# A decoder layer in one kernel: a twentieth home for the experts' weights, a new order in the output product, and another way to seed the last sums

## The chip, the cores and the metric

The kernel runs on one core of a Trainium2 chip. The core has TensorE (PE in the profile; PEld is its weight load), VectorE (DVE), ScalarE (ACT), GpSimd (POOL) and SyncE (SP), which here issues the DMAs. They are ordered among themselves by semaphores alone. The metric is the device time of one execution in microseconds (us), the median of several. Before the change it is 561.03 us, the median of three runs from 559.46 to 561.70.

## The reference

256 tokens with 1024 features pass one layer of a decoder. First a mixer of three branches (gated delta rule, stick-breaking attention, a gated linear recurrence), whose results are raised to 1024 features, weighed by gates, summed and multiplied by `w_out`; then a layer norm; then a mixture of 16 experts, of which a router picks two for each token; then a second layer norm.

```python
def hybrid_mixer(...):
    ...
    gates = jax.nn.sigmoid((x @ w_merge + b_merge)...)
    merged = gates[0] * (y_a @ w_up_dn) + gates[1] * (y_b @ w_up_sb) + gates[2] * (y_c @ w_up_lru)
    return merged @ w_out

x = layer_norm(alpha * x + mix, ln1_g, ln1_b)
# grouped_moe: best group of 4 experts, then its top 2, gate = their softmax scores normalised
h = silu(x @ w1[e]) * (x @ w3[e])
y = sum over e of (h * gate[e]) @ w2[e]
x = layer_norm(alpha * x + y, ln2_g, ln2_b)
```

All is float32. The weights of the 16 experts are 3 x 2 MiB each, 96 MiB in all, and every expert is computed.

## The kernel before

**Dense part.** The projections are computed unit by unit, 1 MiB of weights each. Float32 products are made of three products of the faster float32r kind: ScalarE rounds the weights to a high part (`split_hi`, L653), GpSimd subtracts it from the raw weights to get the low part (`split_lo`, L620, four pieces of 512 columns for a unit), and TensorE adds high x high, high x low (L980) and low x high (L991). Beside these units run the recurrences and the attention.

**The output product** (`merged @ w_out`) has four weight units, OUT0 to OUT0+3: two halves of the features (`kh`) by two halves of the columns (`n`). For each `kh`, each block of 128 tokens `c` and each `n`, TensorE makes eight products with the high weights (L1270), then four with the low ones (L1279), and goes on to the next. So the first token block wants the low part of OUT0+1 right behind its own high products. Between the quarters of the second `kh` stand the transposes of the finished sums (L948) and the router products (L1251).

**Between the two stages.** VectorE makes the residual sum x1 (in `dn[2:4]`), the statistics, the normalised tokens `xhat` (in `xin`), the softmax and the ranks up to the mask of chosen experts (L1768). TensorE meanwhile runs 16 dummy products (`keep_running`, L1297), then multiplies the mask by a triangle of ones (L1302 to L1305, semaphore `pos_psum`), which gives each token its slot in its expert, and runs four more dummies. VectorE turns positions into a 0/1 matrix (`pick_set`, L1773), and TensorE gathers the tokens with it (L1313); ScalarE reads the gather into `xgT` (L902), and the first expert product may start. VectorE splits `xhat` into two parts for the gather (`x1_split`, L1717), then seeds PSUM banks 0 to 3 with alpha x (xhat x ln_g + ln_b) (L1801, L1807, semaphore `seeded`), onto which the experts' results are scattered later (L1371). L1801 reads `xhat` with a stride. The seeds are waited for at the second pair of experts.

**Experts.** They go in eight pairs. A pair has w1, w3 and w2, each in two halves and for two experts, so 12 halves of 1 MiB, 96 in all. The matmuls of both experts of a pair (64 slots each) run side by side in the array (L1346). Halves go round through `PLACES` = 19 homes in SBUF: half k lies in home k mod 19. The first 19 homes become free one by one as the dense part ends; SP waits for each in a fixed order and issues the load (L425). From then on half k waits until TensorE has used half k - 19, counted in twos by the semaphore `used`.

SP's order near the change is: dense units, `load_half(0)` after OUT0+1, halves 1 to 13 between the waits of the merge, 14 to 16 after the last quarter of the output product (`mix_psum`), 17 (home `dn[2:4]`, where x1 lies) once x1 has been transposed and normalised, then halves 19 and 20 behind `used` 1, and only then half 18 (home `xin`), which waits for `seeded`; then the rest.

ScalarE at this place copies the counts (L894), waits for `rounds_ready`, loads the number of rounds (one here) from SBUF and enters a loop in which it first reads the gather.

The masks and constants (`strict`, `upper`, `lower`, `negtri`, `negones`, `ones`, `past_bias`) lie one behind the other in SBUF, and `gwb`, `strict_r` and `ones_r` are laid over them; `rows`, `cols`, `w_ba`, `ba_hi`, `ba_lo`, `w_rt` and `tinyT` are small tensors used in the dense part.

Of the kernel before, what the change touches and what calls it, by code (L numbers as in the profile page):

```python
# [33 lines left out]
P = 128  # L34
D = 1024
T = 256
# [18 lines left out]
PLACES = 19  # L55
# [34 lines left out]
def hybrid_layer(nc: bass.Bass, x, w_in, dn_conv_w, dn_a_log, dn_dt_bias, dn_norm_w, lru_conv_w,  # L90
# [3 lines left out]
    with ExitStack() as ctx:  # L94
        def sb(name, shape, dt=F32):
            return ctx.enter_context(nc.sbuf_tensor(name, shape, dt))
# [62 lines left out]
        ident = sb("ident", [P, P])  # L159
        strict = sb("strict", [P, P])  # L160
# [11 lines left out]
        past_bias = sb("past_bias", [P, 3, P])  # L172
        levels_at = here()
# [8 lines left out]
        rows = sb("rows", [P, P])  # L182
        cols = sb("cols", [P, P])
        w_ba = sb("w_ba", [P, KD, 8])
        ba_hi = sb("ba_hi", [P, KD, 8], F32R)
        ba_lo = sb("ba_lo", [P, KD, 8], F32R)
        w_rt = sb("w_rt", [P, KD, N_EXP])
# [5 lines left out]
        tinyT = sb("tinyT", [8, T])  # L193
# [76 lines left out]
        def heads(b):  # L270
# [15 lines left out]
            slots_moved h_silu h_ready hT_psum hT_ready y_hi_ready scattered_n0 scattered_0 scattered_1 seeded y_final_0 y_final_1  # L286
# [66 lines left out]
        def ring_half(slot, half):  # L353
# [3 lines left out]
        places = [ring_half(3, 0), ring_half(4, 1), ring_half(3, 1), flat(tmp4[:, 2:4, :]), ring_half(5, 0),  # L357
                  ring_half(1, 0), ring_half(2, 0), ring_half(1, 1), ring_half(4, 0), ring_half(2, 1),
                  ring_half(5, 1), flat(dn[:, 0:2, :]), flat(tmp4[:, 0:2, :]), flat(dn[:, 4:6, :]),
                  ring_half(0, 0), ring_half(0, 1), flat(dn[:, 6:8, :]), flat(dn[:, 2:4, :]), flat(xin[:])]  # L360
# [55 lines left out]
        def _(sp):  # L416
# [53 lines left out]
            for n in range(UP0 + 5):  # L470
                if n >= RAW_SLOTS:
                    wait_used(sp, n - RAW_SLOTS)
                if n == 2:
                    sp.dma_start(w_ba[:], w_in[0, :, BA0:BA0 + 8].rearrange("(p k) n -> p k n", k=KD)
                                 ).then_inc(S["ba_in"], 16)
# [14 lines left out]
            load_half(0)  # L490
# [3 lines left out]
            load_half(1)  # L494
            sp.wait_ge(S["yc_ready"], 1)
            load_half(2)
# [148 lines left out]
        def _(act):  # L645
# [249 lines left out]

            act.wait_ge(S["rounds_ready"], 1)
# [46 lines left out]
        def _(pe):  # L943
# [311 lines left out]
            for kh in range(2):  # L1255
                pe.wait_ge(S["merged_split"], kh + 1)
                for c in range(TC):
                    for n in range(2):
                        u = OUT0 + 2 * kh + n
                        wh, wl = (t.rearrange("p (k n) -> p k n", k=4)  # L1260
                                  for t in (hi_place(u), lo_place(u)))
                        mh, ml = (t[:, 4 * kh:4 * kh + 4, c * P:(c + 1) * P] for t in (xh, xl))
                        pe.wait_ge(S["hi_ready"], u + 1)

                        last_quarter = 2 * c + n == 3
                        halves = LAST_HALVES if last_quarter else (slice(0, 512),)
                        for cols_n in halves:
                            for k in range(4):
                                for part in (mh, ml):
                                    mm(mix_part(c, n, cols_n), part[:, k, :], wh[:, k, cols_n],  # L1270
                                       start=(kh == 0 and k == 0 and part is mh), stop=False,
                                       skip_group_check=True)
                        if kh == 1 and last_quarter:
                            router_product(0)
                            transpose_t(1, 0)
                        wait_lo(u)
                        for cols_n in halves:
                            for k in range(4):
                                last = mm(mix_part(c, n, cols_n), mh[:, k, :], wl[:, k, cols_n],  # L1279
                                          start=False, stop=(kh == 1 and k == 3), skip_group_check=True)  # L1280
                            if kh == 1:
                                last.then_inc(S["mix_psum"], 1)
                        if kh == 0 and last_quarter:
                            last.then_inc(S["mix_half"], 1)
                        if kh == 1 and 2 * c + n == 2:
                            transpose_t(0, 0)
                            transpose_t(0, 1)
# [5 lines left out]
            def keep_running(n, banks):  # L1293

                for k in range(n):

                    mm(bank(banks[k % len(banks)]), ones_r[:], bc(strict_r[:], 1, 4), start=True, stop=True, skip_group_check=True)  # L1297

            keep_running(16, (7, 1, 2, 3))
# [7 lines left out]
            keep_running(4, (7,))  # L1307
# [122 lines left out]
        def _(dve):  # L1430
# [481 lines left out]
```

## Time and profile before

| | us |
|---|---|
| median of three runs | 561.03 (559.46 to 561.70) |
| the profiled execution | 561.62 |
| its span | 559.80 |
| TensorE busy | 538.6 (96% of the span) |
| VectorE, ScalarE, GpSimd busy | 227.0, 220.4, 219.1 |
| bytes read from HBM | 146.19 MB |

The span is the time from the first to the last instruction that the profile shows; the execution is 1.82 us longer. TensorE's busy time counts overlapped matmuls by their modelled ends, so 96% doesn't mean a full array. In the slices of the page each column is a fortieth of the span, 14.0 us. In timelines the bracket behind a row is the engine's idle time before it and what ended it. A row of several instructions (x16) has the time of all.

### The profile page before, as it was taken

To read this page: it belongs to the slowest core of one execution; us is meant where nothing else is said; L and a number is where in the kernel's file an instruction comes from. 1 tells how busy PE (TensorE), PEld (TensorE's weight loads), DVE (VectorE), ACT (ScalarE), POOL (GpSimd) and SP (SyncE) were. 2 spreads that over 40 slices of the span, in tenths; PEclk is the share of its full clock that TensorE was granted. 3 is DMA by queue.
4 is the path that set the end of the run, shared out by engine and by line. 5 is a ranking of instruction groups with operands and counts; after the bars stand their busy time and mean duration, and the time that the engine had idled before them with its cause. 6 is when DMAs were issued, how large, how long until landed. Compare 5 with 4: busy or idle time off the path is not lost.

```text
span 559.8 us, 8599 instructions
## 1 busy us (share of the span) xinstructions
PE 538.6 (96%) x3517; PEld 400.6 (72%) x3517; DVE 227.0 (41%) x371; ACT 220.4 (39%) x272; POOL 219.1 (39%) x195
## 2 busy tenths in 40 slices
PE   8999999999999999999998999999999999999895
PEld 8999879999999998898997885335443543354234
DVE  3699427522221796244676268111120202031106
ACT  4443792342355754769984054012110201020103
POOL 8486696835437585466699600000000000000001
PEclk9999999999999999999999889999999999999999
DMA  9865542434233442324799965999999999999992
GB/s 288 230 186 151 157 148 81 148 88 139 77 122 105 151 150 77 132 94 152 235 415 412 420 261 178 427 420 421 420 421 420 421 421 420 421 421 420 423 396 91
DMA packets 56685, 147.80 MB, mean 264 GB/s; under 512 B 6349, under 2 KB 37190, under 8 KB 44614
## 3 DMA queue, kind: packets, MB, share of 16 engines
q1 hardware_dynamic: 55360, 146.93, 69.3%
q8 instruction: 28, 0.46, 0.3%
q10 hardware_dynamic: 1286, 0.32, 0.3%
q14 instruction: 11, 0.09, 0.1%
HBM read 146.19 MB, written 1.05 MB: 263 GB/s over the span
## 4 chain that ended last, share of the span: by engine, by line
PE 68%; DMA 5%; POOL 4%; DVE 3%; ACT 3%; issue 1%; DVEq 0%; SPq 0%; ACTq 0%; POOLq 0%
PE ps L1346 26%; PE ps L980 14%; PE ps L991 7%; DMA ring<-in_moe_w_dram 5%; PE ps L1313 3%; POOL w_lo L620 3%; PE ps L948 3%; PE ps L1371 2%; PE ps L1270 2%; PE ps L1127 2%; PE ps L1120 2%; POOL out_lo L620 2%; PE ps L1279 1%; PE ps L1297 1%; ACT w_hi L653 1%
## 5 line engine op out<-in xcount | busy, mean ns | idle before, releaser
L620 POOL TENSOR_TENSOR w_lo<-ring,w_hi 128x512 fp32r<-128x512 f32 x136 | 179.6, 1353 | 98.2 <-ACT w_hi L653 97.9
L980 PE MATMUL ps<-xh,w_hi 128*128 128x256 f32 x464 | 116.3, 290 | 2.0 <-DVE vc L1467 1.1
L980 PE MATMUL ps<-xl,w_hi 128*128 128x256 f32 x464 | 112.8, 283 | 0.0
L641 POOL TENSOR_TENSOR ring<-ring 128x512 f32<-128x512 f32 x2 | 2.6, 1282 | 236.9 <-ACT ring L938 236.9
L980 PEld LDWEIGHTS ps<-xh,w_hi 128*128 128x128 f32 x464 | 88.6, 191 | 3.9 <-DVE vc L1467 1.3
L980 PEld LDWEIGHTS ps<-xl,w_hi 128*128 128x128 f32 x464 | 88.8, 191 | 0.5 <-issue 0.5
L1346 PE MATMUL ps<-ring,qk 128*64 128x512 f32 x320 | 84.9, 594 | 3.0 <-DMA dn<-in_moe_w_dram 1.3
L653 ACT ACTIVATE w_hi<-ring 128x2048 fp32r<-128x2048 f32 x35 | 67.0, 1914 | 23.6 <-PE ps L991 16.3
L991 PE MATMUL ps<-xh,w_lo 128*128 128x256 f32 x480 | 64.6, 285 | 0.0
L1346 PEld LDWEIGHTS ps<-ring,qk 128*64 128x64 f32 x320 | 26.9, 137 | 51.9 <-issue 50.9
L991 PEld LDWEIGHTS ps<-xh,w_lo 128*128 128x128 f32 x480 | 60.2, 191 | 0.5 <-POOL w_lo L620 0.2
L1346 PE MATMUL ps<-ring,yT 128*64 128x512 f32 x168 | 49.7, 595 | 0.2 <-ACT yT L913 0.2
L1838 DVE TENSOR_TENSOR yT<-yT,ps 128x512 f32<-128x512 f32 x8 | 5.5, 688 | 98.2 <-PE ps L1346 98.2
L1346 PE MATMUL ps<-dn,qk 128*64 128x512 f32 x104 | 39.4, 594 | 0.0
L1850 DVE SCALAR_TENSOR_TENSOR y_slot_lo<-ps,small,y_slot_hi 128x512 fp32r<-128x512 f32 x16 | 12.0, 751 | 56.7 <-ACT y_slot_hi L920 56.7
L920 ACT ACTIVATE y_slot_hi<-ps,small 128x512 fp32r<-128x512 f32 x16 | 11.0, 688 | 54.5 <-PE ps L1346 54.5
L913 ACT ACTIVATE yT<-ps 128x512 f32<-128x512 f32 x8 | 4.8, 599 | 65.9 <-PE ps L948 65.9
L1346 PE MATMUL ps<-tmp,qk 128*64 128x512 f32 x64 | 28.8, 592 | 1.3 <-DMA dn<-in_moe_w_dram 1.3
L1346 PEld LDWEIGHTS ps<-ring,yT 128*64 128x64 f32 x168 | 15.3, 137 | 19.6 <-issue 18.7
L911 ACT ACTIVATE yT<-ps 128x512 f32<-128x512 f32 x8 | 4.8, 598 | 51.7 <-PE ps L1346 51.7
L980 PE MATMUL ps<-held,w_hi 128*128 128x256 f32 x96 | 23.5, 285 | 0.0
L980 PE MATMUL ps<-y_lo,w_hi 128*128 128x256 f32 x96 | 23.3, 283 | 0.0
(336 smaller groups left out, 921.1 us busy)
## 6 DMA issues: line engine op xcount, KB each, us to landing
ring<-in_moe_w_dram SPq DMA_DIRECT2D x60, 1024.0 KB, 21.1
dn<-in_moe_w_dram SPq DMA_DIRECT2D x20, 1024.0 KB, 23.1
ring<-in_w_in_dram SPq DMA_DIRECT2D x17, 1024.0 KB, 5.8
ring<-in_w_merge_dram SPq DMA_DIRECT2D x12, 1024.0 KB, 5.3
tmp<-in_moe_w_dram SPq DMA_DIRECT2D x10, 1024.0 KB, 22.4
xin<-in_moe_w_dram SPq DMA_DIRECT2D x4, 1024.0 KB, 23.0
ring<-in_w_up_dn_dram SPq DMA_DIRECT2D x2, 1024.0 KB, 5.0
ring<-in_w_up_sb_dram SPq DMA_DIRECT2D x2, 1024.0 KB, 5.0
```

The source lines that it names most:

```text
L620: last = nc.gpsimd.tensor_tensor(lo_place(n)[:, part], raw_unit(n)[:, part], hi_place(n)[:, part].bitcast(F32), ALU.subtract)
L653: nc.scalar.activation(hi_place(n), raw_unit(n), ACT.Copy).then_inc(S["hi_ready"], 1)
L948: return nc.tensor.transpose(dst, src, ident[0:k, 0:k])
L980: mm(dst[j], wh[:, k, o:o + P], rhs[:, k, :], start=(k == 0 and rhs is x_hi and j % 2 == 0), stop=False, skip_group_check=True)
L991: last = mm(dst[j], wl[:, k, o:o + P], x_hi[:, k, :], start=False, stop=(k == ks - 1), skip_group_check=True)
L1120: last = mm(heads(3 + 2 * c)[:, h, :], AT[:, c, h, :], M[:, c, h, :], start=True, stop=True)
L1127: last = mm(heads(4 + 2 * c)[:, h, :], MT[:, c, h, :], XS[:, c, h, :], start=True, stop=True)
L1270: mm(mix_part(c, n, cols_n), part[:, k, :], wh[:, k, cols_n], start=(kh == 0 and k == 0 and part is mh), stop=False, skip_group_check=True)
L1313: last = mm(bank(4 + q)[:, k * SET:(k + 1) * SET], half[:, c, 2 * q + k, :], pick_r[:, c, :], start=(first and k == 0 and (c, half) == par ...
L1346: last = mm(dst[e * SLOTS:(e + 1) * SLOTS, :], lhsT[:, half * steps + k, e * SLOTS:(e + 1) * SLOTS], w[:, k, n * 512:(n + 1) * 512], start ...
L1371: last = mm(bank(2 * c + half), pickT[:, i % 2, c * P:(c + 1) * P], part[:, half * 512:(half + 1) * 512], start=False, stop=False, skip_gr ...
L1850: stt(y_slot_lo[:, part], bank(6 + half), slot_gate[:, i % 2:i % 2 + 1], y_slot_hi[:, part].bitcast(F32), ALU.mult, ALU.subtract).then_inc ...
```

## The change

- `PLACES` is 20. The new home, `late_home`, is 8 KiB a partition and lies over the masks and the small tensors, which are moved together for it (with a filler up to its size). SP loads it after `pos_psum`.
- The home in `tmp4[2:4]` is now the first in the list. SP issues its half among the dense units, when the unit behind the last block-diagonal gate is done and ahead of the load of the first up weights. The following homes keep their places in SP's order, so each has an index one higher up to the fourth.
- Half 18 (home `dn[2:4]`) waits for the new semaphore `sums_begun`, half 19 (home `xin`) for `x1_split`; both stand ahead of the waits for `used`.
- Seeds: ScalarE writes xhat into PSUM banks 0 to 3 by two ACTIVATEs from x1, behind the counts; VectorE multiplies in place, PSUM to PSUM, and no longer reads `xin`.
- Output product: for the first `kh` all four groups of high products come first, then the four of low ones; the order of groups is by `n`, then `c`. The second `kh` has the old order.
- 12 dummies in place of 16 ahead of the mask; the four behind it use the gathered tokens' high part as operands, and wait for it (`x1h_ready` 1).

The diff, cut to its core:

```diff
-PLACES = 19
+PLACES = 20
...
+        late_home = again("late_home", [P, UNIT], strict_at, F32)
...
-        places = [ring_half(3, 0), ring_half(4, 1), ring_half(3, 1), flat(tmp4[:, 2:4, :]), ring_half(5, 0),
+        places = [flat(tmp4[:, 2:4, :]), ring_half(3, 0), ring_half(4, 1), ring_half(3, 1), ring_half(5, 0),
...
-                  ring_half(0, 0), ring_half(0, 1), flat(dn[:, 6:8, :]), flat(dn[:, 2:4, :]), flat(xin[:])]
+                  ring_half(0, 0), ring_half(0, 1), flat(dn[:, 6:8, :]), late_home[:], flat(dn[:, 2:4, :]), flat(xin[:])]
...
+                if n - RAW_SLOTS == n_dense.index(30):
+                    load_half(0)
...
             load_dense(OUT0 + 1)
-            load_half(0)
+            load_half(1)
...
             sp.wait_ge(S["merged_ready"], 2)
-            load_half(1)
+            load_half(2)
             sp.wait_ge(S["yc_ready"], 1)
-            load_half(2)
             load_half(3)
...
-            sp.wait_ge(S["x1T_psum"], MIXED)
-            sp.wait_ge(S["xhat_ready"], TC)
+            sp.wait_ge(S["pos_psum"], 1)
             load_half(17)
-            sp.wait_ge(S["used"], 1)
-            load_half(PLACES)
-            load_half(PLACES + 1)
-            sp.wait_ge(S["seeded"], 2 * TC)
+            sp.wait_ge(S["sums_begun"], TC)
             load_half(18)
-            for k in range(PLACES + 2, HALVES - 2):
+            sp.wait_ge(S["x1_split"], TC)
+            load_half(19)
+            for k in range(PLACES, HALVES - 2):
...
+            for c in range(TC):
+                step(nc.scalar.activation(flat(ps[:, 2 * c:2 * c + 2, :]), x1[:, c], ACT.Identity,
+                                          scale=rstd2[:, c:c + 1], bias=nmr[:, c:c + 1]), "sums_begun")
...
-            for kh in range(2):
-                pe.wait_ge(S["merged_split"], kh + 1)
+            pe.wait_ge(S["merged_split"], 1)
+            for n in range(2):
                 for c in range(TC):
...
+                    out_hi_products(0, c, n)
+            for n in range(2):
+                for c in range(TC):
+                    last = out_lo_products(0, c, n)
+            last.then_inc(S["mix_half"], 1)
+
+            pe.wait_ge(S["merged_split"], 2)
+            for c in range(TC):
+                for n in range(2):
+                    out_hi_products(1, c, n)
+                    if 2 * c + n == 3:
+                        router_product(0)
+                        transpose_t(1, 0)
+                    out_lo_products(1, c, n)
+                    if 2 * c + n == 2:
+                        transpose_t(0, 0)
+                        transpose_t(0, 1)
...
-            keep_running(16, (7, 1, 2, 3))
+            keep_running(12, (7, 1, 2, 3), ones_r[:], bc(strict_r[:], 1, 4))
...
-            keep_running(4, (7,))
+            pe.wait_ge(S["x1h_ready"], 1)
+            keep_running(4, (7,), x1h[:, 0, 0, :], flat(x1h[:, 0, 0:4, :]))
...
-                by_feature = xhat_k[:, c].rearrange("p k d -> p d k")
+                dve.wait_ge(S["sums_begun"], c + 1)
                 for n in range(2):
                     part = slice(n * 512, (n + 1) * 512)
-                    last = stt(bank(2 * c + n).rearrange("p (d k) -> p d k", k=KD),
-                               by_feature[:, n * 512 // KD:(n + 1) * 512 // KD, :], ALPHA,
-                               ln_g_row[:, part].rearrange("p (d k) -> p d k", k=KD), ALU.mult, ALU.mult)
+                    last = stt(bank(2 * c + n), bank(2 * c + n), ALPHA, ln_g_row[:, part], ALU.mult, ALU.mult)
```

`out_hi_products` and `out_lo_products` hold the old loops over the eight high and the four low products of one quarter, with the waits for their weights.

## Rows read from the trace of the kernel before

**Rows 1.** The slices of the page: GB/s in 40 slices of 14 us.

```profile
GB/s 288 230 186 151 157 148 81 148 88 139 77 122 105 151 150 77 132 94 152 235 415 412 420 261 178 427 420 421 420 421 420 421 421 420 421 421 420 423 396 91
```

**Rows 2.** Windows: length, busy us (count) of five engines, clock, DMA share, GB/s.

```profile
325.00:330.00 5.00, 4.55 (x39) 4.11 (x39) 3.35 (x8) 1.46 (x3) 0.00 (x0) 1.00 0.16 38
...
340.00:345.00 5.00, 4.60 (x33) 3.26 (x34) 4.79 (x10) 2.93 (x7) 0.00 (x0) 1.00 0.25 100
...
360.00:400.00 40.00, 40.00 (x200) 16.84 (x198) 7.28 (x12) 6.00 (x10) 0.00 (x0) 1.00 1.01 421
...
500.00:535.00 35.00, 31.05 (x146) 11.71 (x144) 3.48 (x5) 3.17 (x5) 0.00 (x0) 1.00 1.01 421
```

**Rows 3.** Timeline of SP's DMA issues: start, us, line, tile<-tensor, count.

```profile
234.17 8.84 SPq L468 DMA_DIRECT2D ring<-in_w_up_dn_dram  x2
...
329.71 6.15 SPq L425 DMA_DIRECT2D dn<-in_moe_w_dram  x2
...
346.84 0.80 SPq L425 DMA_DIRECT2D ring<-in_moe_w_dram  x2
...
348.09 0.33 SPq L425 DMA_DIRECT2D xin<-in_moe_w_dram  x1
```

**Rows 4.** Timeline of TensorE, the three waits in the last pair of experts.

```profile
524.86 0.61 PE L1346 MATMUL ps<-ring,qk 128*64 128x512 f32 x1 [1.32 <-DMA dn<-in_moe_w_dram]
...
529.83 0.61 PE L1346 MATMUL ps<-tmp,qk 128*64 128x512 f32 x1 [1.32 <-DMA dn<-in_moe_w_dram]
...
534.80 3.65 PE L1346 MATMUL ps<-ring,qk 128*64 128x512 f32 x16 [1.31 <-DMA ring<-in_moe_w_dram]
```

**Rows 5.** Timeline of TensorE, output product, dummies and mask product.

```profile
299.35 0.40 PE L1270 MATMUL ps<-out_hi,xh 128*128 128x512 f32 x1
...
306.31 1.19 PE L1279 MATMUL ps<-out_lo,xh 128*128 128x512 f32 x4 [2.06 <-POOL out_lo L620]
...
331.70 5.47 PE L1297 MATMUL ps<-strict_r,ones_r 128*128 128x512 f32 x16
...
337.01 0.18 PE L1302 MATMUL ps<-mask_r,strict_r 128*128 128x32 f32 x1
```

**Rows 6.** The chain that ended last, in order of time: start, us, what.

```profile
317.47 1.81 PE ps L1270 x8
...
319.28 0.91 PE ps L1279 x4
...
380.14 1.13 PE ps L1371 x4
```

**Rows 7.** Timeline of GpSimd, its last eight pieces.

```profile
306.34 10.12 POOL L620 TENSOR_TENSOR w_lo<-ring,out_hi 128x512 fp32r<-128x512 f32 x8
```

**Rows 8.** Windows of TensorE alone: length, busy, granted clock, DMA share, GB/s.

```profile
307.00:312.00 5.00, 5.00 (x18) 0.66 1.02 423
...
331.00:336.00 5.00, 5.00 (x20) 0.66 1.01 418
```

**Rows 9.** Timeline of VectorE: mask, split of the second tokens, first seed.

```profile
336.36 0.19 DVE L1768 SCALAR_TENSOR_TENSOR mask_r<-small 128x32 fp32r<-128x32 f32 x1
...
339.30 1.23 DVE L1717 TENSOR_TENSOR xl<-xin,xh 128x1024 fp32r<-128x1024 f32 x1
...
341.44 2.04 DVE L1801 SCALAR_TENSOR_TENSOR ps<-xin,ln_g_row 128x512 f32<-128x512 f32 x2
```

**Rows 10.** Timeline of ScalarE: weights, two 128x1024 copies, counts, first gather read.

```profile
253.07 1.91 ACT L653 ACTIVATE w_hi<-ring 128x2048 fp32r<-128x2048 f32 x1
...
272.79 1.06 ACT L837 ACTIVATE dn<-dn 128x1024 f32<-128x1024 f32 x1
...
333.16 2.28 ACT L889 ACTIVATE xin<-dn,small 128x1024 f32<-128x1024 f32 x1
...
337.90 0.19 ACT L894 ACTIVATE small<-ps 128x16 f32<-128x16 f32 x1
...
342.07 3.76 ACT L902 ACTIVATE qk<-ps,lnk 128x256 f32<-128x256 f32 x8 [3.98 <-PE ps L1313]
```

More of the change, by code:

```diff
@@ L159, in hybrid_layer @@
         ident = sb("ident", [P, P])
+        strict_at = here()
         strict = sb("strict", [P, P])
@@ L172, in hybrid_layer @@
         past_bias = sb("past_bias", [P, 3, P])
+        rows = sb("rows", [P, P])
+        cols = sb("cols", [P, P])
+        w_ba = sb("w_ba", [P, KD, 8])
+        ba_hi = sb("ba_hi", [P, KD, 8], F32R)
+        ba_lo = sb("ba_lo", [P, KD, 8], F32R)
+        w_rt = sb("w_rt", [P, KD, N_EXP])
+        tinyT = sb("tinyT", [8, T])
+        sb("filled", [P, UNIT - (here() - strict_at) // 4])
+        late_home = again("late_home", [P, UNIT], strict_at, F32)
         levels_at = here()
@@ L181, in hybrid_layer @@
         before = sb("before", [P, PER_GROUP, PER_GROUP])
[L182 to L187, printed above, removed]
         eps = sb("eps", [P, 2])
@@ L192, in hybrid_layer @@
         rounds_i = sb("rounds_i", [P, 1], I32)
-        tinyT = sb("tinyT", [8, T])
         def dn4(n):
@@ L285, in hybrid_layer @@
             pick_ready pick_gate_ready gathered xgT_act xgT_dve used y0_psum pickT_psum pickT_ready
-            slots_moved h_silu h_ready hT_psum hT_ready y_hi_ready scattered_n0 scattered_0 scattered_1 seeded y_final_0 y_final_1
+            slots_moved h_silu h_ready hT_psum hT_ready y_hi_ready scattered_n0 scattered_0 scattered_1 sums_begun seeded y_final_0 y_final_1
             dve_order act_order pool_order""".split()}
@@ L1253, in router_product @@
                 last.then_inc(S["rt_psum"], 1)
-            for kh in range(2):
-                pe.wait_ge(S["merged_split"], kh + 1)
-                for c in range(TC):
[L1258 to L1287, printed above, removed]
@@ new lines, in out_hi_products @@
+            def out_hi_products(kh, c, n):
+                u = OUT0 + 2 * kh + n
+                wh = hi_place(u).rearrange("p (k n) -> p k n", k=4)
+                mh, ml = (t[:, 4 * kh:4 * kh + 4, c * P:(c + 1) * P] for t in (xh, xl))
+                pe.wait_ge(S["hi_ready"], u + 1)
+                for cols_n in LAST_HALVES if 2 * c + n == 3 else (slice(0, 512),):
+                    for k in range(4):
+                        for part in (mh, ml):
+                            mm(mix_part(c, n, cols_n), part[:, k, :], wh[:, k, cols_n],
+                               start=(kh == 0 and k == 0 and part is mh), stop=False, skip_group_check=True)
@@ new lines, in out_lo_products @@
+            def out_lo_products(kh, c, n):
+                u = OUT0 + 2 * kh + n
+                wl = lo_place(u).rearrange("p (k n) -> p k n", k=4)
+                mh = xh[:, 4 * kh:4 * kh + 4, c * P:(c + 1) * P]
+                wait_lo(u)
+                for cols_n in LAST_HALVES if 2 * c + n == 3 else (slice(0, 512),):
+                    for k in range(4):
+                        last = mm(mix_part(c, n, cols_n), mh[:, k, :], wl[:, k, cols_n],
+                                  start=False, stop=(kh == 1 and k == 3), skip_group_check=True)
+                    if kh == 1:
+                        last.then_inc(S["mix_psum"], 1)
+                return last
@@ L1290, in _, with keep_running @@
             router_product(1)
-            def keep_running(n, banks):
+            def keep_running(n, banks, stay, move):
                 for k in range(n):
-                    mm(bank(banks[k % len(banks)]), ones_r[:], bc(strict_r[:], 1, 4), start=True, stop=True, skip_group_check=True)
-            keep_running(16, (7, 1, 2, 3))
+                    mm(bank(banks[k % len(banks)]), stay, move, start=True, stop=True, skip_group_check=True)
+            keep_running(12, (7, 1, 2, 3), ones_r[:], bc(strict_r[:], 1, 4))
             pe.wait_ge(S["mask_ready"], 1)
```

## The prediction

> **What bounds the kernel now.** I read four views in this order. The slices of the page come first: from slice 25 (350 us) to slice 38 the transfers run at 420 to 427 GB/s, while slices 23 and 24 (322 to 350 us) stand at 261 and 178 [rows 1]. So the experts' stage runs beside a saturated weight stream, and just ahead of it the stream has a hole. The windows show where the hole lies: 38 GB/s in 325 to 330, 100 GB/s in 340 to 345, 421 GB/s from 360 on [rows 2]. The queue of DMA issues says why: all 19 homes are full or busy. Of eighteen halves the last two are issued at 329.71 and some 6 us later, and then SP issues nothing until 346.84, when TensorE has used the first weights; the home in xin follows at 348.09, once the sums are seeded [rows 3].
>
> Does TensorE feel it? One half is 1 MiB; at 421 GB/s that is 1.0486/0.421 = 2.49 us, and the two halves (two experts) that a group of 16 products needs take 4.98 us, while the 16 products take 3.65 us. TensorE catches up with the stream, and in the last pair of experts it waits three times, 1.32 + 1.32 + 1.31 = 3.95 us, 4.97 us apart [rows 4]. Up to there the experts' stage is TensorE's own pace; these 3.95 us are all that the stream costs.
>
> Last, the stretch ahead of the experts. TensorE starts the output product at 299.35, waits 2.06 us at 306.31 for GpSimd's low half [rows 5], and later takes its last wait-bound product group of the second half at 319.28 [rows 6]. GpSimd itself runs without a pause: the last eight 512-column pieces (two units) go from 306.34 for 10.12 us, so the last low half is there at 316.46 [rows 7]. The granted clock falls behind the 2.06 us wait and again beside the dummy products: both 5 us windows have a mean of 0.66 [rows 8], which of the two levels 2.4 and 1.2 GHz is 3.4 us at the lower and 1.7 us of work lost in each.
>
> **The change part by part.** The sum is made against the profiled execution: 561.62 us, with a span of 559.80.
>
> *High halves first in the output product.* Before, each group is high products (1.81 us [rows 6]), then low (0.91). Now the four high groups run at once: 4 x 1.81 + about 0.15 for the group that is split in two = 7.4 us from 299.35, to 306.8; by then GpSimd has both low halves (its next unit starts at 306.34 [rows 7]). The four low groups take 4 x 0.91 = 3.7, to 310.5. Second half: high to 312.3; its low half is ready at 306.34 + 5.06 = 311.4, so low to 313.2; high to 315.0; then the last low half is wanted, which GpSimd has at 316.46. So a wait of 1.4 us is new there, and the group that began at 319.28 begins at 316.46: **2.8 us** gained, not the 4.1 that the first half alone gives (314.6 to 310.5). GpSimd is late next. VectorE has its sum of columns 0 to 511 earlier too, and all that follows to the router moves by 2.8. Bounds: above, 2.8, since GpSimd's chain does not move; below, 2.8 - 1.7 = 1.1, if the clock falls behind the new wait as behind the old one. I take 2.8: the three waits of 1.3 us lie in a stretch with clock 1.00 [rows 2], and 1.4 is nearer to these than to 2.06.
>
> A rule of the Trainium skill speaks against this. "TensorE: Matmul & The Clock Gate", section "HAM oscillation — how this bites in real kernels", says that a burst of matmuls behind a long enough wait for its operand starts at the lower clock, so that each wait costs more than its length. The trace agrees at 2.06 us and does not at 1.3 us. Were it to hold at 1.4 us, the sum would be 1.7 us worse; that is rival 1.
>
> *Twelve dummies for sixteen.* The 16 dummy products run from 331.70 for 5.47 us and the mask product follows at 337.01 [rows 5]; the mask is ready at 336.36 + 0.19 = 336.55 [rows 9]. Without four of them (0.22 each at full clock) TensorE is done near 336.1 and waits for the mask: **0.4 us** gained, with VectorE's softmax and ranks late next. Below: in an execution in which the clock does not fall beside the dummies, 12 of them end at 331.7 + 12 x 0.22 = 334.4, TensorE idles 2.2 us, and the clock can fall in the gather instead: up to 1.7 us lost. I take +0.4. The last four dummies only change their operands.
>
> *The sums begun by ScalarE.* Two ACTIVATEs of 128x1024 go in between the counts (337.90 + 0.19 = 338.09) and the read of the gathered tokens (342.07) [rows 10]. ScalarE there waits for TensorE's gather, so this is under cover. Price of one: 1.06 us from the plain 128x1024 row, 2.28 us from the one that reads with a stride (both [rows 10]); the new ones read x1 in its own order, so 1.06: 338.1 + 2.1 = 340.2, which leaves 1.9 us. In it ScalarE must still read the number of rounds and enter its loop; the trace bounds this by 342.07 - 339.3 = 2.8 us (it had from the rounds to its first read) and by zero. So lateness at the first read lies between 0 and 338.1 + 4.6 + 2.8 - 342.1 = 3.4 us. I take 0: the engine was waiting, and sequencing is short beside that. VectorE: its four products by ln_g read PSUM in plain order in place of xin with a stride (2.04 us for two, start 341.44 [rows 9]); they wait for ScalarE's 340.2, which is before 341.44, and TensorE wants the seeded sums first at 380.14 [rows 6]. Cost nothing, whichever way they go.
>
> *Homes and their order.* Half 0 now goes to the home in tmp, which is free once the recurrence and the block-diagonal gates are through; SP issues it before the first up weights, at 234.17 [rows 3], in slices with 94 to 152 GB/s [rows 1]. The up weights behind it land 2.5 us later, at about 242, and ScalarE takes them at 253.07 [rows 10]: hidden. In the saturated stretch from 280 on there is 1 MiB less to move; the output's last weights land 2.5 us earlier, but GpSimd, not these, sets that stage: nothing. The new home over the masks opens at the position product, 337.3; x1's home when the sums are begun, 340.2 (before, it was the one issued some 6 us after 329.71); xin's home once VectorE has split the tokens, 339.3 + 1.23 = 340.5 [rows 9], and not at 348.09. So by 341 twenty halves are issued instead of eighteen, in a hole of the stream, and what starts at TensorE's first use, 346.84, is the half two further on. The stream is **2 x 2.49 = 4.98 us** ahead, measured from TensorE's start. SP waits in order past these three; none comes after 346.84, so nothing queues behind them.
>
> Then the waits: the first of 1.32 us is met with 4.98 - 1.32 = 3.66 to spare. TensorE no longer stops, so its lead on the stream grows by 1.32 at each step: 2.3 to spare at the second, 1.0 at the third. All **3.95 us** go; the last two halves keep about 2 us, as scatter and transposes (2.5 us) lie between. Bounds: 1.46 would stay if but one half were won (gain 2.49), and 3.95 is all there is.
>
> *Sum.* 561.62 - 2.8 - 0.4 - 3.95 = 554.5. The profiled run is 0.59 above the median of the three, 561.03, whose spread is 2.24. Part of that spread is likely the clock falling or not behind the old wait; where it doesn't fall the old kernel is faster and the new one not, as GpSimd sets it. So I take off half, 0.3: **554.2 us**.
>
> **Rivals.**
> 1. The clock falls behind the new 1.4 us wait, or in the gather behind the idle that the fewer dummies leave. For: it fell behind 2.06 us [rows 5, 8]. Against: not behind the 1.3 us waits [rows 2, 4]. Price 1.7: 554.2 + 1.7 = 555.9.
> 2. ScalarE's seeds delay the first read. For: they stand ahead of it in its order. Against: it idles until 342.07 [rows 10]. Price up to 3.4, half of it 1.7: 555.9, at most 557.6.
> 3. The homes don't give two halves: the new ones open too late, or the stream has a pause before the first use. Then 1.46 us of waits stay (one half won), 555.7, or all 3.95 (none), 558.2. Against: three homes open 6 us or more before 346.84.
> 4. Slower than before: the four dummies taken away and the wait at the mask let the clock fall ahead of the gather, and it stays at 0.50 through it and the first pair's products, from 338.7 to about 357. At half the clock half of that time is lost, 9.2 us: 554.2 + 9.2 = 563.4. It decides from 2 x 7.15 = 14.3 us at 0.50 on. Against: each stretch at 1.2 GHz here is 3.4 us [rows 8].
>
> **How the numbers follow.** Forecast 0.52 (its own range 552.8 to 555.4), rival 1 0.18, rival 2 0.11, rival 3 0.11, rival 4 0.04, and 0.04 for something unseen of either size. 554.2 is the likeliest; a gain that I missed is possible below. The range 552.3 to 557.8 takes in rivals 1, 2 and most of 3. About 0.5% (2.8 us, limits 558.2 and 563.8 to be told from no change) is what a measurement here can separate: faster 0.90, same 0.06 (the worst of rivals 2 and 3 together, and a short rival 4), slower 0.04.
>
> **What would show it.** Output stage: no TensorE wait near 306, one of about 1.4 us for GpSimd near 315, and the group after it starting at 316.5. Mask product 3.2 us earlier, at about 333.8. DMA in the 10 us before the first expert product near 400 GB/s for most of it, and three issues between 334 and 338. First expert product at 343.15 - 3.2 = 339.95. No wait for DMA in the last pair, with the last scatter some 7 us earlier. ScalarE's two new rows at 1.06 us each, ending ahead of the gather. The prediction is wrong if TensorE still waits for the stream (step of the homes), if a row of 0.50 stands in the gather or near 317 (step of the clock), or if ScalarE's first read comes more than 0.4 us behind its gather group (step of the seeds).

## The result and the profile after

The changed kernel takes 554.39 us, the median of four executions (554.12 to 555.95), beside 561.37 for the kernel before on the same chip. The ratio is 0.9888 with a 95% interval from 0.9862 to 0.9913: some 1.1% faster. The profiled execution took 554.17 us with a span of 552.1, that is 7.45 us and 7.7 us less than the one profiled before.

The slices of the page, GB/s first, as in [rows 1] (one slice is now 13.8 us). The hole of slices 23 and 24 (261 and 178) is half filled: 253 and 357. In the 10 us before the first expert product the stream runs at 355 GB/s, where it ran at 307 before; the prediction named 400 for most of them.

```profile
GB/s 283 238 192 139 173 129 101 153 77 144 87 77 153 91 158 134 77 229 100 207 387 414 418 253 357 406 421 423 418 423 418 423 421 422 421 420 423 418 394 83
```

The queue of DMA issues, to be read against [rows 3]: half 0 leaves ahead of the up weights at 233.97. The twentieth home, x1's home and xin's home follow at 334.62, 337.95 and 338.32. All three are issued before TensorE has used its first experts' weights; the tmp home is the first to be loaded again behind that, at 343.93.

```profile
233.97 0.33 SPq L429 DMA_DIRECT2D tmp<-in_moe_w_dram  x1
...
234.34 8.46 SPq L472 DMA_DIRECT2D ring<-in_w_up_dn_dram  x2
...
334.62 0.33 SPq L429 DMA_DIRECT2D late_home<-in_moe_w_dram  x1
...
337.95 0.33 SPq L429 DMA_DIRECT2D dn<-in_moe_w_dram  x1
...
338.32 0.43 SPq L429 DMA_DIRECT2D xin<-in_moe_w_dram  x1
...
343.93 0.33 SPq L429 DMA_DIRECT2D tmp<-in_moe_w_dram  x1
```

The waits of TensorE by what ended them (total, times, longest). The two rows of DMA are gone: TensorE waits for no experts' weights at all. The 2.06 us for `out_lo` of [rows 5] have become 1.4 for `w_lo`, and the mask has a row of 0.3.

```profile
PE ps L1281 <- POOL w_lo L623: 1.4, 1, 1.4
...
PE ps L1322 <- DVE mask_r L1789: 0.3, 1, 0.3
...
PE ps L1367 <- ACT qk L909: 0.4, 1, 0.4
```

The same in the timeline of TensorE: the high products of the first half still start at once, the wait stands at 316.37 (before: a group at 319.28, [rows 6]), and 12 dummies end ahead of the mask.

```profile
299.14 0.40 PE L1271 MATMUL ps<-out_hi,xh 128*128 128x512 f32 x1
...
316.37 1.20 PE L1281 MATMUL ps<-w_lo,xh 128*128 128x512 f32 x4 [1.42 <-POOL w_lo L623]
...
329.08 4.58 PE L1317 MATMUL ps<-strict_r,ones_r 128*128 128x512 f32 x12
...
333.98 0.28 PE L1322 MATMUL ps<-mask_r,strict_r 128*128 128x32 f32 x1 [0.31 <-DVE mask_r L1789]
```

ScalarE, against [rows 10]: the two seeds together 2.45 us, and before the first read only 1.23 us idle are left of 3.98.

```profile
335.25 0.18 ACT L897 ACTIVATE small<-ps 128x16 f32<-128x16 f32 x1
...
335.47 2.45 ACT L900 ACTIVATE ps<-dn,small 128x1024 f32<-128x1024 f32 x2
...
339.15 3.76 ACT L909 ACTIVATE qk<-ps,lnk 128x256 f32<-128x256 f32 x8 [1.23 <-PE ps L1334]
```

From the chain that ended last: the first expert products, a later run of 64, and the last 96 products of the experts in one piece of 20.75 us, where the kernel before had three stops [rows 4].

```profile
340.23 13.98 PE ps L1367 x64
...
390.82 13.88 PE ps L1367 x64
...
510.04 20.75 PE ps L1367 x96
```

### The profile page after: what moved, and what is told of

Same layout as the page of the kernel before. It is cut to its first block, busy times and chain, and to the rows that moved or that the text cites. A ratio compares the mean times of both kernels' runs of the same rounds, so it can differ in the third digit from the quotient of the medians.

```text
span 552.1 us, 8595 instructions
## 1 busy us (share of the span) xinstructions
PE 534.7 (97%) x3513; PEld 397.1 (72%) x3513; DVE 225.6 (41%) x371; ACT 222.7 (40%) x274; POOL 219.0 (40%) x195
## 4 chain that ended last, share of the span: by engine, by line
PE 70%; POOL 6%; DVE 4%; ACT 3%; issue 2%; DVEq 0%; ACTq 0%; POOLq 0%
PE ps L1367 30%; PE ps L987 14%; PE ps L998 7%; POOL w_lo L623 5%; PE ps L955 3%; PE ps L1334 3%; PE ps L1392 3%; PE ps L1134 2%; PE ps L1127 2%; POOL out_lo L623 2%; ACT w_hi L656 1%; PE ps L1216 1%; DVE qk L1658 1%; PE ps L1225 1%; PE ps L1271 1%
## 5 line engine op out<-in xcount | busy, mean ns | idle before, releaser
L644 POOL TENSOR_TENSOR ring<-ring,dn 128x512 f32<-128x512 f32 x2 | 2.6, 1278 | 229.4 <-ACT ring L945 229.3
L1367 PE MATMUL ps<-ring,qk 128*64 128x512 f32 x320 | 80.6, 593 | 0.0
L1367 PE MATMUL ps<-ring,yT 128*64 128x512 f32 x160 | 42.6, 595 | 0.3 <-ACT yT L920 0.3
L1367 PE MATMUL ps<-dn,qk 128*64 128x512 f32 x96 | 42.6, 593 | 0.0
L1367 PEld LDWEIGHTS ps<-ring,yT 128*64 128x64 f32 x160 | 13.2, 137 | 22.2 <-issue 21.0
L1367 PEld LDWEIGHTS ps<-dn,qk 128*64 128x64 f32 x96 | 13.1, 137 | 13.7 <-issue 13.7
```

Source lines behind the costliest of these rows:

```text
L1367: last = mm(dst[e * SLOTS:(e + 1) * SLOTS, :], lhsT[:, half * steps + k, e * SLOTS:(e + 1) * SLOTS], w[:, k, n * 512:(n + 1) * 512], start ...
```

## The experiments

Times are medians of five rounds unless said otherwise. The executions of most kernels fall into two groups some 1.5 to 2 us apart, so that a median depends on how many fell in each; I give the groups where that matters. The kernel before, over all its executions: near 559.5 and near 561.5. On the chips of the experiments its median was 559.88, 561.28, 559.66 and 559.57, by how many fell in each.

**1. How much the new homes give: two halves held back.**

```diff
             sp.wait_ge(S["sums_begun"], TC)
+            sp.wait_ge(S["used"], 1)
             load_half(18)
```

> The changed kernel, but halves 18 and 19 wait for TensorE's first use of weights as well, so that 18 halves are issued before it as in the kernel before. My theory: the stream is two halves (4.98 us) later, and the three waits of TensorE for weights in the last pair come back, 3.95 us of waiting. Beside them each of the three groups that starts from a stop takes 3.65 us and not 3.49, as the trace after has it, 0.5 to 0.8 more: 558.4 to 559.2 us. Rival: the gain of the experts' stage came from the order of homes or the seeds, 554.4.

Measured: 559.31 us, 4.9 above the changed kernel. Its timeline has the three waits back, each of the old length:

```profile
522.09 3.65 PE L1368 MATMUL ps<-ring,qk 128*64 128x512 f32 x16 [1.30 <-DMA ring<-in_moe_w_dram]
...
527.07 3.65 PE L1368 MATMUL ps<-ring,qk 128*64 128x512 f32 x16 [1.33 <-DMA ring<-in_moe_w_dram]
...
532.05 0.61 PE L1368 MATMUL ps<-ring,qk 128*64 128x512 f32 x1 [1.32 <-DMA dn<-in_moe_w_dram]
```

The new homes, seeds and all the rest of the change are in this kernel; only the moment of two DMA issues differs, and with them of what SP issues next:

```profile
344.04 0.33 SPq L429 DMA_DIRECT2D dn<-in_moe_w_dram  x1
...
344.43 0.42 SPq L429 DMA_DIRECT2D xin<-in_moe_w_dram  x1
...
344.89 0.43 SPq L429 DMA_DIRECT2D tmp<-in_moe_w_dram  x1
```

In the changed kernel these stood at 337.95, 338.32 and 343.93. So the two issues carry 4.9 us. It also shows what a stop costs: a group of 16 products that ends in a stop takes 3.65 us, while in a run of 64 each 16 take 13.88/4 = 3.47.

**2. One half held back.**

```diff
             sp.wait_ge(S["x1_split"], TC)
+            sp.wait_ge(S["used"], 1)
             load_half(19)
```

> As the run before, but only half 19 is held back. My theory: the stream is one half (2.49 us) later than in the changed kernel, the first of the three waits stays away and about 1.5 us of waiting is left in the other two: 555.9 to 556.2 us. Rival (all or nothing, the stream pauses anyway ahead of TensorE's first use): 554.4, or 558.4 to 559.2.

Measured: 556.87 us. The waits:

```profile
526.13 3.65 PE L1368 MATMUL ps<-ring,qk 128*64 128x512 f32 x16 [0.58 <-DMA ring<-in_moe_w_dram]
...
531.10 0.61 PE L1368 MATMUL ps<-ring,qk 128*64 128x512 f32 x1 [1.32 <-DMA dn<-in_moe_w_dram]
```

0.58 + 1.32 = 1.90 us of waiting with one half, 3.95 with two, none with neither: the dose follows the halves, and all-or-nothing falls. My 1.46 was 0.44 short. The median lies 2.5 us above the changed kernel, 0.7 more than expected; the lowest executions are at 556.6. The trace of this run is of its highest execution (558.12 us), in which the clock fell in the gather, behind a wait of 1.9 us for the mask.

**3. The output product back in its old order, and the new order alone.**

```diff
-            for n in range(2):
-                for c in range(TC):
-                    out_hi_products(0, c, n)
-            for n in range(2):
-                for c in range(TC):
-                    last = out_lo_products(0, c, n)
+            for c in range(TC):
+                for n in range(2):
+                    out_hi_products(0, c, n)
+                    last = out_lo_products(0, c, n)
```

> The changed kernel with the first half of the output product in its old order (each group of high products followed by its low ones). My theory: TensorE waits about 2.1 us for the low half of the second output unit again, and the group that waits for GpSimd at 316.4 starts later: 2.8 us later where the clock falls behind that wait, 0.9 to 1.1 where it doesn't. So 555.3 to 557.2 us against 554.4, by how often the clock falls. Rival: GpSimd's last low half sets the stage whatever the order, 554.4.

Measured: 556.85 us, 2.5 above; groups at 556.2 to 556.3 and 557.4 to 558.5. The other way round, the kernel before with the new order alone:

> The kernel before with the new order of the output product alone. My theory: the stage ends with GpSimd's last low half; gain 2.8 us where the clock fell before, about 0.9 where it didn't, and the three waits for weights stay at 1.3 us each, since the stream starts with TensorE's first use and moves with it: 558.6 to 560.5 us against 561.4. Rival: the time won ahead of the experts is given back as longer waits for the stream: 561.4.

Measured: 559.17 us beside 559.88 for the kernel before on the same chip, ratio 0.9976 (0.9965 to 0.9988). All twelve executions lie between 558.5 and 559.6, in one group. The first four rows are TensorE's waits in it; the last two are of the changed kernel with the old order (L1281, L1320):

```profile
PE ps L1274 <- POOL w_lo L620: 1.4, 1, 1.4
...
522.33 0.61 PE L1359 MATMUL ps<-ring,qk 128*64 128x512 f32 x1 [1.31 <-DMA dn<-in_moe_w_dram]
...
527.33 0.61 PE L1359 MATMUL ps<-tmp,qk 128*64 128x512 f32 x1 [1.34 <-DMA dn<-in_moe_w_dram]
...
532.29 3.65 PE L1359 MATMUL ps<-ring,qk 128*64 128x512 f32 x16 [1.31 <-DMA ring<-in_moe_w_dram]
...
306.67 1.34 PE L1281 MATMUL ps<-out_lo,xh 128*128 128x512 f32 x4 [2.04 <-POOL out_lo L623]
...
336.97 0.28 PE L1320 MATMUL ps<-mask_r,strict_r 128*128 128x32 f32 x1 [1.93 <-DVE mask_r L1787]
```

So the order alone doesn't get the waits for weights shorter or longer: the stream starts at TensorE's first use and moves with it, and the rival that they grow falls. What the order is worth depends on the clock: it takes away the executions near 561.5, and gives little on those near 559.5.

**4. The kernel before once more, for a profile of its lower group** (one round).

> The kernel before, unchanged, for a second profile of it. Its executions form two groups, near 559.5 and near 561.5. My theory: in the lower group the clock does not fall behind the 2.06 us wait of the output product, or falls at no cost; in the upper it does, as in the profile shown. A profile near 559.5 would show a granted clock of 1.00 in 307 to 312; one near 561.5 repeats 0.66 there. Rival: the groups differ in the time of the stream or elsewhere.

Measured: eight executions, three from 558.9 to 559.6 and five from 561.1 to 561.8; the profiled one took 559.64. The same 2.1 us wait for `out_lo` is in it. Windows of TensorE (length, busy, granted clock, DMA share, GB/s), of this execution and, below, of the one in [rows 8]:

```profile
306.00:312.00 6.00, 5.69 (x33) 1.00 1.02 423
...
330.00:336.00 6.00, 5.01 (x25) 1.00 1.01 423
...
306.00:312.00 6.00, 5.69 (x19) 0.72 1.02 423
...
330.00:336.00 6.00, 6.00 (x30) 0.72 0.94 378
```

1.00 in both stretches against 0.72 in both. By the chain of either execution the first expert product starts at 341.26 and not at 343.15, which is 1.9 of the 2.0 us between the two executions:

```profile
341.26 13.98 PE ps L1346 x64
...
343.15 13.98 PE ps L1346 x64
```

Of this, 1.62 us are there when VectorE writes the mask (334.74 for 336.36), and so come from the fall behind the old wait; the rest comes from the dummies, which end late in one execution and not in the other. One kernel, one wait, two outcomes: these two traces show where the two groups can come from. Against this execution the new order alone brings the first expert product from 341.26 to 340.70, 0.6 us, where the one of [rows 6] gives 2.45.

**5. The number of dummies.** Three kernels: the changed one again, 16, and none.

```diff
-            keep_running(12, (7, 1, 2, 3), ones_r[:], bc(strict_r[:], 1, 4))
+            keep_running(16, (7, 1, 2, 3), ones_r[:], bc(strict_r[:], 1, 4))
```

> The changed kernel itself, as a reference for the runs beside it and to see how its executions spread. Its four timed executions were 554.12, 554.17, 554.61 and 555.95. The traces of the first experiments show why there may be two groups: with the clock falling beside the dummy products (costless, 554.2) or, later, in the gather behind a wait of 1.9 us for the mask (1.3 to 1.7 us more, 555.9). Expected: both groups, the lower one the more frequent, median 554.2 to 554.6. Rival: the spread has another cause, and the times fill the stretch between evenly.

> The changed kernel with 16 dummies ahead of the mask instead of 12. My theory of the prediction: in an execution in which the clock falls beside the dummies the mask product waits for them, 0.4 us more, 554.6. In the others 16 dummies leave TensorE idle for 1.0 us and not 1.9, the clock does not fall in the gather, and the executions near 555.9 go away, 554.2. Median 554.3 to 554.6, with a smaller spread. Rival: the two groups stay as they are, since the number of dummies does not matter to the clock.

> The changed kernel with no dummies ahead of the mask (the four behind it stay). My theory: TensorE is idle for some 4.5 us ahead of the mask product, the clock falls there in every execution and stays at 1.2 GHz through the gather and perhaps the first products of the experts: 1.5 to 2.5 us more, 555.7 to 556.8, in one group. Rival: the clock is back by the gather thanks to the four behind the mask, 554.2.

Measured: changed kernel 555.24 us (554.38, 554.56, 554.60, 555.89, 556.68, 557.37); with 16 dummies 554.66 (554.51 to 554.72, all in 0.21 us); with none 556.29 (556.17 to 556.99). The one with none does not compute the layer's result. As I read the kernel, it leaves part of the seeds out of the last sums, since it is the dummies that start PSUM banks 1 to 3 ahead of them; no run shows this reading. The instructions are otherwise the same, so it is used for its times alone. Windows of the three in this order:

```profile
330.00:333.00 3.00, 3.00 (x10) 0.59 1.01 426
...
336.00:339.00 3.00, 3.00 (x25) 1.00 0.88 309
...
330.00:333.00 3.00, 3.00 (x15) 1.00 1.01 429
...
336.00:339.00 3.00, 2.82 (x24) 1.00 0.98 317
...
333.00:336.00 3.00, 1.43 (x5) 0.50 1.00 421
...
336.00:339.00 3.00, 3.00 (x15) 0.62 0.81 238
```

In the first the clock falls beside the dummies (0.59), where it costs nothing, and is back in the gather. In the second it does not fall in any of these windows. In the third it is down from the wait of 4.7 us for the mask into the gather (0.50, then 0.62), and its lowest times are 1.7 us above those of the changed kernel beside it. With sixteen none of five executions is in the upper group, at 0.1 us on the lower (554.66 beside 554.56, the median of the three low ones). Five are few against 4 of 10, but the nine executions of experiment 8, which keep the sixteen, have none 1.5 us above their lowest either. Where the upper group comes from is seen in the next trace.

**6. Half 0 loaded late.**

```diff
-                if n - RAW_SLOTS == n_dense.index(30):
-                    load_half(0)
...
             load_dense(OUT0 + 1)
+            load_half(0)
             load_half(1)
```

> The changed kernel, but half 0 is loaded behind the output's second unit, where the kernel before loaded its first half, so the saturated stretch from 276 us carries 1 MiB more. My theory: nothing depends on it. The output's last weights land 2.5 us later, about when they did before, ahead of GpSimd's need, and the halves 14 to 16 start behind the output product all the same: 554.4 us. Rival: this relief is what lets the twentieth home pay, as without it halves 12 and 13 are still under way when 14 to 16 are issued, and the stream ahead of the experts starts up to 2.5 us later; then one of the waits in the last pair comes back, up to 1.5 us: 555.9.

Measured: 554.27 us (554.14, 554.21, 554.21, 554.34, 555.78, 556.63). The lower group is where the changed kernel has it: the early load gives nothing. The profiled execution is the one of 555.78, and shows rival 1 of the prediction in its second form: the clock does not fall beside the 12 dummies, they end early, the wait for the mask is 1.9 us, and the clock is down in the gather. Its first expert product comes at 341.83 for 340.23, which is the whole distance to the 554.17 of the changed kernel.

```profile
PE ps L1320 <- DVE mask_r L1787: 1.9, 1, 1.9
...
330.00:333.00 3.00, 2.52 (x12) 1.00 1.03 431
...
336.00:339.00 3.00, 3.00 (x16) 0.60 0.96 328
```

**7. The seeds twice,** with 16 dummies.

```diff
             for c in range(TC):
+                for _ in range(1):
+                    step(nc.scalar.activation(flat(ps[:, 2 * c:2 * c + 2, :]), x1[:, c], ACT.Identity,
+                                              scale=rstd2[:, c:c + 1], bias=nmr[:, c:c + 1]))
                 step(nc.scalar.activation(flat(ps[:, 2 * c:2 * c + 2, :]), x1[:, c], ACT.Identity,
                                           scale=rstd2[:, c:c + 1], bias=nmr[:, c:c + 1]), "sums_begun")
```

> The changed kernel with 16 dummies and each of ScalarE's two seeding ACTIVATEs run twice, 2.45 us more on ScalarE ahead of its first read of the gather (where it idled 1.23 us in the changed kernel). It measures what the entry into the loop costs behind the seeds. My theory: the seeds end 1.2 us after the time at which the first read starts now, and the entry adds between 0 and 1.2 us: TensorE's first expert product 1.2 to 2.5 us later, 555.9 to 557.1 us against 554.66. Rival: the reads are not on the path, since TensorE waits for the gather's second half and VectorE's split anyway: 554.7.

Measured: 557.43 us, 2.8 above the kernel with 16 dummies (lower group 556.47, 1.8 above). ScalarE:

```profile
335.38 1.21 ACT L901 ACTIVATE ps<-dn,small 128x1024 f32<-128x1024 f32 x1
...
339.11 1.21 ACT L903 ACTIVATE ps<-dn,small 128x1024 f32<-128x1024 f32 x1
...
341.31 3.75 ACT L912 ACTIVATE qk<-ps,lnk 128x256 f32<-128x256 f32 x8 [0.99 <-ACT ps L903]
...
PE ps L1370 <- ACT qk L912: 2.5, 1, 2.5
```

The last seed ends at 340.32 and the first read starts at 341.31: the load of the number of rounds and the entry into the loop cost 0.99 us. TensorE waits 2.5 us for it instead of 0.4, and the clock falls on top (0.72 in 342 to 348). So in the changed kernel the seeds end at 335.47 + 2.45 = 337.92, the read could start at 338.91, and it starts at 339.15: the cover was down to 0.24 us.

**8. A version that beats both.** GpSimd's last low half was the one wait left in the output product. VectorE is idle there, for 7.0 us ahead of 313.24 in the changed kernel. Both versions have 16 dummies, and TensorE waits for the new semaphore `lo_last`. First all of the unit goes to VectorE:

```diff
-            for n in range(10, N_DENSE):
+            for n in range(10, N_DENSE - 1):
                 split_lo(n)
...
+            last_u = OUT0 + 3
+            dve.wait_ge(S["hi_ready"], last_u + 1)
+            for o in range(0, UNIT, LO_PART):
+                part = slice(o, o + LO_PART)
+                last = tt(lo_place(last_u)[:, part], raw_unit(last_u)[:, part],
+                          hi_place(last_u)[:, part].bitcast(F32), ALU.subtract)
+            step(last, "lo_last")
```

> The changed kernel with 16 dummies, and the low half of the output's last weight unit made by VectorE (four pieces of 128x512 behind its split of the merged sums, about 0.7 us each, where it was idle) instead of GpSimd. My theory: in the output product only GpSimd's last unit is late, and with it gone the 1.42 us wait goes and nothing takes its place, since GpSimd has the third unit's low half at 311.3, ahead of its use at 312.1, and the stream's lead moves with TensorE's first use: 554.66 - 1.4 = 553.2 us. Rival: the stream is the next bound, as it has but 1.0 us to spare in the last pair, and a wait for weights comes back there: 553.2 to 554.2. Second rival: other softmax phases let the clock fall elsewhere, 554.7.

Measured: 553.71 us, 0.95 less than with 16 dummies alone, not 1.4. VectorE's four pieces, GpSimd's unit beside them, and TensorE's wait:

```profile
304.53 6.16 DVE L1717 TENSOR_TENSOR w_lo<-ring,out_hi 128x512 fp32r<-128x512 f32 x4
...
306.82 6.25 POOL L623 TENSOR_TENSOR w_lo<-ring,out_hi 128x512 fp32r<-128x512 f32 x4
...
313.12 1.20 PE L1284 MATMUL ps<-w_lo,xh 128*128 128x512 f32 x4 [0.73 <-POOL w_lo L623]
```

A piece on VectorE takes 1.54 us, not 0.7: in the kernel before, a subtraction of two SBUF tensors of twice the columns takes it 1.23 us, with GpSimd idle [rows 9]. GpSimd's four take 6.25 us where its eight of [rows 7] took 10.12. The Trainium skill ("GPSIMD Engine Reference", section "Specifications") lists GpSimd's SBUF interfaces as shared with VectorE, with contention for VectorE instructions that have two SBUF inputs; these have two, and the trace agrees: GpSimd's first two pieces take 1.62 and 1.74 us while VectorE works, and its last takes 1.27 again, when VectorE is through. Then two pieces each (`range(UNIT // 2, UNIT, LO_PART)` on VectorE, the first two on GpSimd):

> The changed kernel with 16 dummies and the last unit's low half shared: GpSimd makes its first two pieces, VectorE the last two (right behind its split of the merged sums). With all four on VectorE each piece took 1.54 us and GpSimd's unit beside them 6.3 us and not 5.1, which left a new wait of 0.73 us for the third unit. My theory: the two engines slow each other only while both work on SBUF operands, so 3.1 us of VectorE cost GpSimd about 0.6; the third unit's low half is then there near 311.9, just ahead of its use at 312.1, and the last one near 314.5, ahead of 314.8: no wait in the output product, 554.66 - 1.42 = 553.2 us, 0.5 under the run with four. Rival: the slowing is not in proportion to the overlap, one of the two waits stays at 0.3 us or more, 553.5 to 553.8.

Measured: 552.81 us (552.37 to 553.27), ratio to the kernel before 0.9873 (0.9855 to 0.9892). GpSimd's six pieces end at 314.94, TensorE waits for neither, and its list of waits has no row of GpSimd there.

```profile
304.64 2.76 DVE L1717 TENSOR_TENSOR w_lo<-ring,out_hi 128x512 fp32r<-128x512 f32 x2
...
306.94 8.00 POOL L623 TENSOR_TENSOR w_lo<-ring,out_hi 128x512 fp32r<-128x512 f32 x6
```

## Why the prediction held, and where it did not

The time forecast was 554.2 and 554.39 was measured. The two large steps act where they were forecast to, and the experiments show both; but the closeness is in part luck, since terms that were off cancel. Between the two profiled executions the homes gave 0.8 us more than forecast, the way to the first expert product 0.3 less (343.15 - 340.23 = 2.92 for 3.2), and the time outside the span grew by 0.25. The sum of 554.5 for the profiled execution compares with 554.17.

- **Homes (3.95 us forecast).** Right in its place and cause: experiments 1 and 2 switch the waits on one by one. Undersized: from the first expert product to ScalarE's last read of the experts' result it was 548.05 - 343.15 = 204.90 us before and is 540.39 - 340.23 = 200.16, a gain of 4.74. The difference is the cost of stopping: four groups of 16 at 3.65 us instead of a run at 3.47. A wait's row says how long the engine stood, not what the stop costs besides. So TensorE gains on the stream by 4.97 - 3.47 = 1.5 us at each step, not by the 1.32 of the prediction. By this estimate 4.98 - 3 x 1.5, some 0.5 us, was to spare at the third wait, and not 1.0. That holding one half back left 1.90 us of waits and not 1.46 fits this: 4.5 - 2.49 is 2.0. (Slice 38 of [rows 1] is at 396 GB/s and not at 420 to 427, as the prediction reads it; nothing rests on that.) The rule of the Trainium skill cited in the prediction ("TensorE: Matmul & The Clock Gate", section "HAM oscillation — how this bites in real kernels"), that a burst behind a long enough wait starts at the lower clock, is not what makes it: the clock was 1.00 there [rows 2]. Nor does the trace agree with it to the letter at the 2.06 us wait, as the prediction has it: the burst of 306.31 began at full clock, with products of 0.40 to 0.42 us up to 307.58, and was slow only from 307.81 on (0.61 each).
- **Order (2.8 us forecast).** In the two profiled executions right to 0.1: a wait of 1.42 us where 1.4 was forecast, the group behind it at 316.37 and not 316.46. The clock did not fall behind that wait in any trace. But 2.8 is what the change gives on an execution in which the clock fell. On one where it didn't, the kernel before has its first expert product at 341.26, and the order alone is worth 0.6, less than the 1.1 that I gave as the lower bound. I had one profile and took its 1.7 us of lost clock for the kernel's own.
- **Dummies (0.4 us forecast, down to -1.7).** The gain is there in the profiled execution: VectorE writes the mask 2.63 us earlier (333.73 for 336.36), the mask product starts 3.03 earlier. The lower bound is there too: 4 of 10 executions of the changed kernel are at 555.9 to 557.4, and the one trace at such a time (555.78, experiment 6) shows rival 1's second form, the clock down in the gather. On the same chip the 12 are a loss by the median (555.24 beside 554.66); over all ten executions the median is 554.6, level with the 16, and only the upper group is worse.
- **Seeds (nothing forecast).** Nothing was lost, but of the 1.9 us between the seeds and the first read only 1.23 were there. The price was 1.21 us each, not the 1.06 of the plain SBUF row. The entry into the loop, for which I had only the bounds 0 and 2.8 and which I called short, takes 0.99 of them and leaves 0.24. The step came out by luck of a quarter of a microsecond; rival 2 deserved more than 0.11.
- **Half 0 (nothing).** Held, by experiment 6.
- **The offset to the median.** I took off 0.3 for the spread of the kernel before and gave its cause as the clock behind the old wait; the two traces of experiment 4 agree. The 0.3 itself was a guess: three of the four executions beside the changed kernel were in the upper group, and between the lower groups the change gives about 5.2 us and not 7.0.
- **Rivals.** 1 happened in its second form in some executions. 2 (late first read), 3 (homes don't pay) and 4 (clock down for 14 us) did not happen; no stretch at 1.2 GHz in any trace here costs more than about 2 us.

Left open: put into the kernel before, the order gives 0.7 us by the medians (0.6 by the traces) and the homes are worth 4.9, which comes near the 5.2 between the lower groups. But undoing the order in the changed kernel costs 2.1 us even between the lower groups (556.2 against 554.1). The one trace of that kernel is of its highest execution. In it the first expert product comes at 344.54 for 340.23, so that all its 4.3 us lie ahead of the experts, and the clock is down both behind the old wait and in the gather, behind a wait of 1.9 us for the mask. One such fall costs about 1.6 us (1.62 at the mask in experiment 4, 1.60 in experiment 6), so by this estimate an execution with one of the two would take 556.9. The lower ones are near that and not at it, and no trace shows them.

## What to carry to other kernels

When a stream of weights only just fails to feed the matmuls at the very end, look for the hole in the stream ahead of the stage, not at its end: two loads issued 6 us earlier were worth 4.9 us at the other end of the kernel, 180 us later. Before trusting one profile, look at what the clock did in it and at the spread of the times; a kernel with short waits has more than one true time, and dummies that keep the outcome the same in every execution can be worth more than the idle time they take. And when work is put ahead of an engine's control flow, count the control flow: here 0.99 us between the last instruction and the first of the loop.

## What was not expected of the hardware

- Behind the same wait of 2.04 to 2.06 us the clock fell to 1.2 GHz in two traces (0.72 as the mean of 306 to 312) and not in a third (1.00), for 1.6 us of time at the mask. Behind waits of 1.3 to 1.42 us it never fell in these traces; behind one of 1.9 us it did three times (experiments 2, 3 and 6), behind 2.5 us (experiment 7) and 4.7 us (experiment 5) once each.
- The clock also fell beside the dummy products, in 7 of the 13 traces that have them, where TensorE had waited 0.34 us at the most in the 10 us before: short transposes and router products came ahead. In the three traces with 12 dummies and without this fall (experiments 2, 3 and 6) the dummies end early and the wait for the mask is 1.9 us.
- VectorE and GpSimd, each subtracting two SBUF tensors of 128x512 floats, took 1.54 us and 1.62 to 1.74 us a piece side by side. GpSimd alone takes 1.27, and VectorE alone 1.23 for twice the columns.
- ScalarE's write of 128x1024 floats from SBUF into two PSUM banks took 1.21 us, more than the 1.06 of a copy within SBUF.
